# Hybrid decoder, down product: the operand differences' plain passes and the running sum of squares go from VectorE to GpSimd

**Trace summary.** How to read it: one execution, slowest core, us unless ns; L and a number is a source line. 1 busy time by engine, 2 the same in 40 slices (tenths; PEclk the granted TensorE clock), 3 DMA queues, 4 the chain that set the end, 5 groups by cost and what they waited for, 6 DMA issues and landing times.

```text
span 1431.4 us, 29219 instructions
## 1 busy us (share of the span) xinstructions
PE 1350.9 (94%) x10870; PEld 1246.0 (87%) x10870; DVE 1153.9 (81%) x2369; ACT 683.3 (48%) x1278; POOL 157.9 (11%) x132
## 2 busy tenths in 40 slices
PE   6999989988999999999889999899989999999997
PEld 5789874788999999999777998748979999999996
DVE  5699898744899999886687988987269999989775
ACT  4533245444556656544354523445344556665443
POOL 0024322111000000000000432221100000000000
PEclk9999999999999999999979999999989999999998
DMA  7443241221523333333544332322323333332333
GB/s 273 126 121 97 74 104 62 82 86 45 163 71 102 108 103 103 92 93 104 167 169 137 100 88 73 91 77 78 90 79 115 89 103 103 103 103 88 110 102 116
DMA packets 224849, 150.02 MB, mean 105 GB/s; under 512 B 14210, under 2 KB 219498, under 8 KB 223446
## 3 DMA queue, kind: packets, MB, share of 16 engines
q1 hardware_dynamic: 222118, 141.09, 33.2%
q0 software_dynamic: 2624, 7.48, 1.4%
HBM read 128.92 MB, written 16.03 MB: 101 GB/s over the span
## 4 chain that ended last, share of the span: by engine, by line
PE 70%; DVE 23%; issue 2%; ACT 2%; POOL 1%; DMA 1%; SPq 0%; DVEq 0%; ACTq 0%
PE PS L1213 24%; PE PS L1277 16%; PE PS L842 8%; PE PS L745 6%; DVE arena L1997 2%; DVE sq_sum L1993 2%; PE PS L969 2%; DVE side L2162 1%; PE PS L1178 1%; PE PS L815 1%; PE PS L761 1%; PE PS L817 1%; DVE b_lo L2482 1%; PE PS L816 1%; DVE w_lo L2315 1%
## 5 line engine op out<-in xcount | busy, mean ns | idle before, releaser
L1213 PE MATMUL PS<-b_hi,a_hi 128*128 128x260 f32 x1008 | 286.1, 284 | 4.3 <-DVE raw_lo L2510 2.7
L1213 PE MATMUL PS<-b_lo,a_hi 128*128 128x260 f32 x1008 | 284.0, 282 | 0.0
L1213 PEld LDWEIGHTS PS<-b_hi,a_hi 128*128 128x128 f32 x1008 | 189.6, 188 | 6.3 <-DVE raw_lo L2510 3.6
L1213 PEld LDWEIGHTS PS<-b_lo,a_hi 128*128 128x128 f32 x1008 | 190.1, 189 | 0.0
L1277 PE MATMUL PS<-hid_hi,a_hi 128*128 128x260 f32 x512 | 144.7, 283 | 0.0
L1277 PE MATMUL PS<-hid_lo,a_hi 128*128 128x260 f32 x512 | 144.3, 282 | 0.0
L2767 POOL TENSOR_TENSOR w_lo<-ring,w_hi 128x1024 fp32r<-128x1024 f32 x36 | 86.4, 2404 | 348.3 <-ACT w_hi L1398 348.3
L842 PE MATMUL PS<-u_hi,w_hi 128*128 128x260 f32 x576 | 123.4, 296 | 0.8 <-POOL w_lo L2767 0.5
L1213 PE MATMUL PS<-b_hi,s_lo 128*128 128x260 f32 x432 | 121.9, 282 | 0.0
L1213 PE MATMUL PS<-b_hi,raw_lo 128*128 128x260 f32 x432 | 121.8, 282 | 0.0
L842 PE MATMUL PS<-m_lo,w_hi 128*128 128x260 f32 x576 | 118.9, 288 | 0.0
(11 more groups left out here) (435 smaller groups left out, 3612.9 us busy)
## 6 DMA issues: line engine op xcount, KB each, us to landing
ring<-in_ffn_gate SPq DMA_DIRECT2D x44, 512.0 KB, 3.6
ring<-in_ffn_up SPq DMA_DIRECT2D x44, 512.0 KB, 3.6
ring<-in_w_in SPq DMA_DIRECT2D x36, 512.0 KB, 3.6
ring<-in_ffn_down SPq DMA_DIRECT2D x64, 256.0 KB, 3.2
x_store<-x SPq DMA_DIRECT2D x4, 2080.0 KB
ring<-in_w_out SPq DMA_DIRECT2D x16, 512.0 KB, 4.4
ring<-in_ffn_down SPq DMA_DIRECT2D x32, 192.0 KB, 2.8
x<-x_store SPq DMA_DIRECT2D x2, 2080.0 KB, 7.8
```

The lines of the kernel that those rows point to most:

```text
L1213: ins = pe.matmul(bank(ACC[up][to])[:, 0:HALF], w[:, k, :], b[:, k, :], start=(start and k == 0 and w is whi and b is bhi), stop=(k == KC ...
```

**Starting point.**

- median of 3 runs: 1436.05 us (1433.2 to 1437.18)
- profiled execution: 1433.2 us, its span 1431.4 us
- TensorE matmul busy: 1350.9 us (94%)
- VectorE busy: 1153.9 us (81%)
- ScalarE busy: 683.3 us (48%)
- GpSimd busy: 157.9 us (11%)
- chain that ended last: PE 70%; DVE 23%
- line 1277 (down product) in that chain: 16%
- granted TensorE clock, mean: 0.973

**Reference program.**

```python
hf = rms_norm(x, p['g_pre_ffn'])
f = (jax.nn.silu(hf @ p['ffn_gate']) * (hf @ p['ffn_up'])) @ p['ffn_down']   # 2816 -> 1024
x = x + rms_norm(f, p['g_post_ffn'])
```

**Patch.** The two "part" differences of each slab (`hidden_parts`), the last passes of `t_made` 3 and 4, and the running sum of squares for m = 1 to 5 are made by GpSimd. The three other passes of a slab stay on VectorE, but stand together ahead of item 4 (slab 0) and item 8 (slab 1), where before all passes were spread over items 4 to 14. The casts `t_hi` and the lower parts `t_lo` come at earlier items, some pieces of the output sums one item later, and `item_lower` stands ahead of `diff_lower`.

```diff
--- before.py
+++ after.py
@@ -480,11 +480,6 @@
         ITEM_BLOCK = [4, 0, 1, 3, 2]
         M1, M2, M3, M4, M5, M6, M7, M8 = 6, 0, 7, 3, 4, 5, 1, 2
         ROUND_OUT = [0, 4, 12, 20]
-        DIFF_PASSES = {4: [("2 lower", 0), ("2 upper", 0)], 5: [("2 sum", 0)], 6: [("3 upper", 0), ("4 upper", 0)],
-                       7: [("3 sum", 0), ("4 sum", 0)], 8: [("2 lower", 1)], 9: [("2 upper", 1)], 10: [("2 sum", 1)],
-                       11: [("3 upper", 1)], 12: [("4 upper", 1)], 13: [("3 sum", 1)], 14: [("4 sum", 1)]}
-        DIFF_UPPER = {6: [(2, 0)], 8: [(3, 0), (4, 0)], 11: [(2, 1)], 14: [(3, 1)], 15: [(4, 1)]}
-        DIFF_LOWER = {8: [(2, 0)], 9: [(3, 0)], 10: [(4, 0)], 15: [(2, 1)], 17: [(3, 1)], 19: [(4, 1)]}
 
         def outs_done(m, kind):
 
@@ -1769,7 +1764,7 @@
 
                     def diff_upper(n, slab):
 
-                        act.wait_ge(*past(layer, *((operand_made, 12 + 3 * slab + 1) if n == 2 else (diff_part, 4 * slab + n))))
+                        act.wait_ge(*past(layer, *((operand_made, 12 + 3 * slab + 1) if n == 2 else (diff_part, 4 + 2 * slab + (n - 2)))))
                         act.copy(t_hi[n][slab], t_made[n][slab]).then_inc(operand_hi, 1)
 
                     def out_squares(m, h=None):
@@ -1823,7 +1818,7 @@
                         if i == UNIT_AT[1] + 7:
                             keep_product(0, M7, 1, item_done(1, W21))
                         item_upper(i)
-                        for n, slab in DIFF_UPPER.get(i, []):
+                        for n, slab in {4: [(2, 0)], 6: [(3, 0)], 7: [(4, 0)], 8: [(2, 1)], 9: [(3, 1)], 10: [(4, 1)]}.get(i, []):
                             diff_upper(n, slab)
                         for m in range(1, KC // 2):
                             if i == UNIT_AT[3 * m] + (4 if m > 1 else 2):
@@ -2577,31 +2572,16 @@
                             dve.wait_ge(*past(layer, products, item_done(SEVEN_UNITS[n - 1], S4)))
                         dve.tensor_tensor(s_made[2][:, :, :], raw[unit % 2][:, 4:8, :], s_made[1][:, :, :], ALU.subtract).then_inc(weight_sums, 1)
 
-                    def diff_pass(what, slab):
+                    def diffs(slab):
 
                         k, n = SLABS[slab]
                         block = lambda t, odd, h: t[:, k + odd:k + 2 * n:2, h * HALF:(h + 1) * HALF].bitcast(F32)
-                        high, made = t_high[2][slab], [None, None] + [t_made[t][slab] for t in (2, 3, 4)]
-                        if what == "2 lower":
-                            dve.wait_ge(*past(layer, products, PRODUCT0))
-                            dve.tensor_tensor(high, block(hid_lo, 1, 1), block(hid_lo, 0, 1), ALU.subtract).then_inc(diff_part, 1)
-                        elif what == "2 upper":
-                            dve.tensor_tensor(made[2], block(hid_hi, 1, 1), block(hid_hi, 0, 1), ALU.subtract).then_inc(diff_part, 1)
-                        elif what == "2 sum":
-                            dve.wait_ge(*past(layer, diff_part, 4 * slab + 2))
-                            dve.tensor_tensor(made[2], made[2], high, ALU.add).then_inc(operand_made, 1)
-                        elif what == "3 upper":
-                            dve.wait_ge(*past(layer, operand_made, 12 + 3 * slab + 1))
-                            dve.tensor_tensor(made[3], made[2], block(hid_hi, 0, 0), ALU.subtract).then_inc(operand_made, 1)
-                        elif what == "4 upper":
-                            dve.wait_ge(*past(layer, operand_made, 12 + 3 * slab + 1))
-                            dve.tensor_tensor(made[4], block(hid_hi, 1, 0), made[2], ALU.subtract).then_inc(operand_made, 1)
-                        elif what == "3 sum":
-                            dve.wait_ge(*past(layer, operand_made, 12 + 3 * slab + 2))
-                            dve.tensor_tensor(made[3], made[3], block(hid_lo, 0, 0), ALU.subtract).then_inc(diff_part, 1)
-                        elif what == "4 sum":
-                            dve.wait_ge(*past(layer, operand_made, 12 + 3 * slab + 3))
-                            dve.tensor_tensor(made[4], made[4], block(hid_lo, 1, 0), ALU.add).then_inc(diff_part, 1)
+                        t2 = t_made[2][slab]
+                        dve.wait_ge(*past(layer, diff_part, 2 * slab + 2))
+                        dve.tensor_tensor(t2, t2, t_high[2][slab], ALU.add).then_inc(operand_made, 1)
+                        dve.wait_ge(*past(layer, operand_made, 12 + 3 * slab + 1))
+                        dve.tensor_tensor(t_made[3][slab], t2, block(hid_hi, 0, 0), ALU.subtract).then_inc(operand_made, 1)
+                        dve.tensor_tensor(t_made[4][slab], block(hid_hi, 1, 0), t2, ALU.subtract).then_inc(operand_made, 1)
 
                     def diff_lower(n, slab):
 
@@ -2724,8 +2704,10 @@
                     hidden_lower(SEVENS - 1, 1)
                     for i in range(2, len(DOWN_ITEMS)):
                         unit, q = DOWN_ITEMS[i]
-                        for what, slab in DIFF_PASSES.get(i, []):
-                            diff_pass(what, slab)
+                        if i == 4:
+                            diffs(0)
+                        elif i == 8:
+                            diffs(1)
                         if unit in SEVEN_UNITS and q == W11:
                             down_sums_123(unit)
                         elif unit in SEVEN_UNITS and q == S2:
@@ -2733,20 +2715,14 @@
                         for m in range(KC // 2 - 1):
                             after = UNIT_AT[3 * m + 3]
                             if m == 0:
-                                pieces = {after + 1: (0, 1), after + 3: (2, 3)}
+                                pieces = {after + 1: (0, 1), after + 4: (2, 3)}
                             else:
-                                pieces = {after: (0,), after + 1: (1, 2), after + 2: (3,), after + 3: (4, 5, 6, 7)}
+                                pieces = {after: (0,), after + 1: (1, 2), after + 2: (3,), after + 3: (4, 5, 6), after + 4: (7,)}
                             for which in pieces.get(i, ()):
                                 out_piece(m, which, 3 * m + 2)
-                        for n, slab in DIFF_LOWER.get(i, []):
+                        item_lower(i)
+                        for n, slab in {5: [(2, 0)], 6: [(3, 0)], 7: [(4, 0)], 9: [(2, 1)], 10: [(3, 1)], 11: [(4, 1)]}.get(i, []):
                             diff_lower(n, slab)
-                        for m in range(1, KC - 2):
-                            if i == UNIT_AT[3 * (m // 2) + 3] + ((6, 8) if m > 1 else (0, 6))[m % 2]:
-                                dve.wait_ge(*past(layer, out_ready, 2 * KC + m + 1))
-                                if m > 1:
-                                    dve.wait_ge(*past(layer, added, KC - 2 + m - 1))
-                                dve.tensor_tensor(sq_sum[:, :], sq_sum[:, :], down_squares[m % 2], ALU.add).then_inc(added, 1)
-                        item_lower(i)
                     for which in range(8):
                         out_piece(KC // 2 - 1, which, len(DOWN_UNITS) - 1)
                     add_normed(3, u, "g_post_ffn")
@@ -2828,6 +2804,19 @@
                             pool.tensor_tensor(squares[:, 0, :], squares[:, 0, :], squares[:, m, :], ALU.add).then_inc(added, 1)
 
                     add_squares(squares, 0, out_ready, 0)
+
+                    def hidden_parts(slab):
+
+                        k, n = SLABS[slab]
+                        if slab:
+                            pool.wait_ge(*past(layer, products, PRODUCT0))
+                        else:
+                            pool.wait_ge(*past(layer, products, 14 * SEVENS + 5))
+                            pool.wait_ge(*past(layer, hidden_lo, 2 * n + k))
+                        for t, to in ((hid_lo, t_high[2][slab]), (hid_hi, t_made[2][slab])):
+                            block = lambda odd, h: t[:, k + odd:k + 2 * n:2, h * HALF:(h + 1) * HALF].bitcast(F32)
+                            pool.tensor_tensor(to, block(1, 1), block(0, 1), ALU.subtract).then_inc(diff_part, 1)
+
                     for pair_at in range(8):
                         made = 2 * pair_at + 1 if pair_at < SEVEN_FROM else 3 * pair_at - SEVEN_FROM + 1
                         pool.wait_ge(*past(layer, hidden_made, made))
@@ -2835,9 +2824,19 @@
                         pool.tensor_tensor(h[:, HALF:T], h[:, HALF:T], h[:, 0:HALF], ALU.subtract).then_inc(hidden_diff, 1)
                     pool.wait_ge(*past(layer, hidden_diff, 8))
                     pool.sem_inc(hidden_diff, 1)
-                    pool.wait_ge(*past(layer, out_ready, 2 * KC + KC - 1))
-                    pool.wait_ge(*past(layer, added, KC - 2 + KC - 3))
-                    pool.tensor_tensor(sq_sum[:, :], sq_sum[:, :], down_squares[0], ALU.add).then_inc(added, 1)
+                    hidden_parts(0)
+                    hidden_parts(1)
+                    for slab in range(2):
+                        for n in (3, 4):
+                            k, nb = SLABS[slab]
```

(8 more changed lines are left out.)

**Forecast.** The prediction took TensorE to bound the down stage. Per layer, 16 us more of mutually excluding work, less 3 us and about 4 of slack, left about 9; two layers add 18 us, giving 1454 us, within 1439 to 1467.

**Effect.** Change in run time: +2.6%.

The changed kernel took 1472.12 us (median of 4 runs, 1471.08 to 1475.23) against 1436.01 us before: 36 us more, a ratio of 1.0259, 95% interval 1.0236 to 1.028.

The account below looks back on a forecast made before the run.

Parts of the forecast that it names:

- TensorE bounds the stage, so relieving VectorE frees nothing: Down stage: TensorE's matmuls fill all 117 us, VectorE only 91.4, so taking passes off VectorE saves nothing there.
- The two engines exclude each other: Down stage: GpSimd and VectorE wait for each other whenever VectorE reads only SBUF; 2.32 us took 4.31 beside a pass.
- The cost of it, about 9 us a layer and 18 us in all: Down stage: TensorE waits for the first lower halves and around items 4 and 8, about 9 us a layer.
- the sum: Mutually excluding work up to item 11's lower half: 16 us more, less 3 us and about 4 of slack.
- The strongest way to the other side: Down stage: GpSimd's passes slip into VectorE's waits or delay it briefly; 1436 us unchanged (chance 0.14) or 1434 (faster: 0.04).

**Why the prediction was half right: one cause found, the other missed.**

**Cause of the outcome.** The change costs 36 us for two reasons of about equal size. (1) GpSimd's passes shut VectorE's operations with two SBUF inputs out while they run, so TensorE waits for lower halves of the down weights; four such passes alone, added to the kernel before as mere onlookers, cost 20.1 us, and the whole change but for the pieces' place cost 21.4 us. (2) Moving the last output pieces one item later put them behind a VectorE wait for a weight DMA, while TensorE needs the PSUM banks that they free; that alone cost 17.1 us. Together 38.5 us (21.4 and 17.1) by the two separate runs, against 36.1 measured. Within the down stages alone, both layers of each profiled execution together (120.8 us each before, from the lower half of the last gate and up weight to the last down matmul), the whole change took 37.8 us more (in an execution 9.6 us above the median), all but the pieces' place 20.5, the moved pieces alone 16.5 and the onlooking passes alone 16.8.

**TensorE bounds the stage, so relieving VectorE frees nothing: right.** Before, TensorE had no gap between the down stage's matmuls (117 us looked at); no part of the down stage got shorter after the change.

**The two engines exclude each other: right.** It was read from a few collisions in the trace of before (2.32 us grown to 4.31 beside a GpSimd pass of 2.38). After the change two lower halves took 5.41 us instead of 1.28. Four onlooking passes had the same effect (5.42 us); twelve fills of 10.97 us in all, which read nothing, had none: 1437.2 us, and the two lower halves at 1.28. The Trainium skill, page "SBUF — State Buffer", section "SBUF: two separate sides", describes this as an exclusive lock on a port pair held for the full instruction, and counts a VectorE operation with two SBUF inputs only against a GpSimd operation that reads SBUF. By that rule the passes should hold such operations up and the fills should not; the runs agree on both.

**The cost of it, about 9 us a layer and 18 us in all: right in size, in part by luck.** With the pieces put back each layer's down stage took 10.2 us longer than before. The steps from the start of one TensorE matmul to the start of the next, 0.12 us where nothing is amiss, give the parts in one layer (waits in what follows are counted in this way): the stage starts 1 us later, 5.0 us of waiting ahead of item 2, 2.3 us lost to 22 matmuls at half clock behind it, and 1.9 us around items 8 and 9. The prediction reached its 9 us by comparing totals of work up to item 11 (16 us more, less 7 us of slack), with waits at the first lower halves and around items 4 and 8. Ahead of items 0 and 1 only the 1 us was lost; the large wait came ahead of item 2, since the held-up gate product (2.92 us instead of 0.69) also delays ScalarE's casts, behind which the cast for item 2 stands. None came around item 4, one around item 8. Waiting and the late start alone make 7.9 us; that the whole came near 9 owes 2.3 us to a clock term that the sum doesn't have.

**The sum had no term for the moved pieces: this step failed.** The prediction weighed the passes and the additions of squares and never costed the moved pieces, though the diff shows them; it gave no reason for putting them at nothing. The measured 1472.1 us lies above its range, which ended at 1467. With the pieces put back the changed kernel took 1457.7 us, close to the 1454 us forecast; the missing 14.5 us are theirs. The trace of before had what was needed: at the first item of a seven-product unit VectorE idled 1.36 us for a weight DMA, harmless there since nothing that TensorE soon wanted stood behind it:

```profile
623.81 0.69 DVE L2565 TENSOR_TENSOR s_made<-ring 128x512 f32<-128x512 f32 x1 [1.36 <-DMA ring<-in_ffn_down]
```

In the code the item that first writes such a bank is the third of its unit; VectorE made the pieces at the fourth item of that unit, and the change put them at the first item of the next one, behind that wait. TensorE's wait in the changed kernel, 2.0 to 2.6 us, three times in each of two layers, is 14 us before any effect of the clock.

**The clock as a multiplier: missing from the sum.** After the 5.0 us wait TensorE's matmuls ran at a granted clock of 0.50 for 4.9 to 5.9 us, in both layers of each of the three kernels that had it. After the shorter waits of 2.0 to 2.6 us the clock fell in 4 of 12 cases: with only the pieces moved, not once in the first layer, and behind two of three waits in the second, where some 30 matmuls lost 3.0 us. The Trainium skill, page "TensorE: Matmul & The Clock Gate", section "What's actually happening", says that the array's clock is gated by its recent activity and knows just 1.2 and 2.4 GHz; the rows here agree, 0.50 and 1.00 and matmuls of 0.42 and 0.28 us. It makes a wait of TensorE dearer than its length: here 5.0 us of waiting cost 7.3 to 7.8.

**The strongest way to the other side**, that GpSimd's passes would slip into VectorE's own waits at no cost, did not come: VectorE's waits around the stage's start, 1.5 us at most, are shorter than one pass of 2.44 us, and a VectorE operation that came 0.85 us after the start of a pass (the lower half at 591.63 us) ended only at 594.2, behind that pass's end at 593.65.

**Not settled.** GpSimd's four late passes and the additions of squares were not run by themselves. The 1.9 us around items 8 and 9 were there with the pieces put back and not with the four onlooking passes alone. They fall on the lower halves of these items, here with the pieces put back, beside the late passes:

```profile
619.27 5.47 DVE L2549 TENSOR_TENSOR raw_lo<-ring,a_hi 128x384 fp32r<-128x384 f32 x2
```

The three VectorE passes that the change stacks right ahead of them delay these halves too, and the shares were not separated. Of the 20.1 us of the onlooking passes, some 3 lie outside the down stages, where the kernels do the same, and have no cause shown. The spread between single executions of one kernel (1452.3 to 1458.3 us with the pieces put back) was not traced to its source either.

**What to carry to other kernels.**

Before giving VectorE's elementwise work to GpSimd, check that GpSimd's operations read SBUF and VectorE's neighbours have two SBUF inputs: then the two do not run side by side, and a pass of 1.23 us turned into 2.4 us during which VectorE's critical operations stand still; the fills tried here, which have no SBUF input, cost nothing. And when a diff moves a step by one place in an in-order queue, list what stands in front of it now (a DMA wait above all) and who waits for it, even if the step costs 0.4 us: it was worth half of this result. Add the cost of half clock to every TensorE wait of several microseconds; behind 5.0 us it was 2.3 to 2.7 us here.

**What the runs showed of the hardware that was not expected.**

- Under contention the two engines alternate, one operation each, at the stage's start: GpSimd's back-to-back passes grew only from 2.44 to 2.88 us, while VectorE's operations of 0.69 us grew to 2.6 to 2.9. GpSimd's long operations thus set the pace of VectorE's.
- GpSimd filled 128 x 1040 f32 in 0.97 us, twelve times in a row, and VectorE's operations beside the fills kept their 0.69 us.
- A TensorE wait of 5.0 us was followed by half clock in 6 of 6 cases; waits of 2.0 to 2.6 us in 4 of 12.
